# Sparse attention's dense tiles issued one step sooner (steps 2, 6, 10, ... in place of 3, 7, 11, ...)

**Profile.** How to read it: one execution, slowest core, us unless ns; L and a number is a source line. 1 busy time by engine, 2 the same in 40 slices (tenths; PEclk the granted TensorE clock), 3 DMA queues, 4 the chain that set the end, 5 groups by cost and what they waited for, 6 DMA issues and landing times.

```text
span 2098.0 us, 25710 instructions
## 1 busy us (share of the span) xinstructions
PE 2051.8 (98%) x10400; PEld 1664.5 (79%) x10400; DVE 1047.4 (50%) x1891; ACT 808.0 (39%) x1533; POOL 259.3 (12%) x331
## 2 busy tenths in 40 slices
PE   7999999999999999999999999999999999999998
PEld 7767788888888767788888888888666888888887
DVE  6375454334437475454334437746566355433443
ACT  5355452222224355443223235353456333322332
POOL 3124410000001114210000000000366000000000
PEclk9999999999999999999999999999999999999999
DMA  6433333333223322233233232433211324323331
GB/s 175 108 81 83 88 96 101 96 96 100 94 93 94 101 57 71 71 106 101 95 96 101 88 93 63 111 71 91 71 56 31 95 86 129 92 93 105 94 96 65
DMA packets 271706, 190.69 MB, mean 91 GB/s; under 512 B 19756, under 2 KB 241124, under 8 KB 271588
## 3 DMA queue, kind: packets, MB, share of 16 engines
q1 hardware_dynamic: 264080, 174.28, 28.5%
q0 software_dynamic: 7360, 14.72, 3.1%
q10 hardware_dynamic: 148, 0.04, 0.0%
HBM read 183.72 MB, written 4.24 MB: 90 GB/s over the span
## 4 chain that ended last, share of the span: by engine, by line
PE 89%; DVE 5%; ACT 4%; POOL 1%; issue 1%; ACTq 0%; DVEq 0%
PE bank L639 52%; PE bank L685 8%; PE bank L686 8%; PE bank L687 8%; PE bank L785 3%; PE bank L752 2%; PE bank L771 2%; DVE x_residual L1194 1%; PE bank L873 1%; DVE weights_hi_lo L1049 1%; ACT arena L1825 1%; PE bank L875 1%; PE bank L874 1%; PE bank L745 1%; PE bank L757 1%
## 5 line engine op out<-in xcount | busy, mean ns | idle before, releaser
L639 PE MATMUL bank<-h_features,weights_hi_lo 128*128 128x512 f32 (+1 forms) x5112 | 1112.9, 378 | 5.2 <-DVE weights_hi_lo L1049 3.0
L639 PEld LDWEIGHTS bank<-h_features,weights_hi_lo 128*128 128x128 f32 x5112 | 916.4, 189 | 187.0 <-DVE weights_hi_lo L1049 4.5
L1049 DVE TENSOR_TENSOR weights_hi_lo<-weights,weights_hi_lo 128x1024 fp32r<-128x1024 f32 (+2 forms) x337 | 395.6, 1178 | 490.7 <-ACT weights_hi_lo L1773 490.2
L1773 ACT ACTIVATE weights_hi_lo<-weights 128x1024 fp32r<-128x1024 f32 (+2 forms) x337 | 338.1, 1007 | 281.7 <-PE bank L687 247.5
L685 PE MATMUL bank<-weights_hi_lo,hidden 128*128 128x512 f32 x528 | 205.9, 390 | 0.0
L687 PE MATMUL bank<-weights_hi_lo,hidden 128*128 128x512 f32 x528 | 205.5, 389 | 0.0
L686 PE MATMUL bank<-weights_hi_lo,hidden 128*128 128x512 f32 x528 | 205.4, 389 | 0.0
L1882 ACT ACTIVATE arena<-arena 128x512 f32<-128x512 f32 x66 | 41.7, 632 | 270.3 <-DVE arena L1204 270.3
L2278 POOL TENSOR_SCALAR arena<-arena,row_stats 128x256 f32<-128x256 f32 (+5 forms) x140 | 128.5, 929 | 135.5 <-DVE row_stats L1122 73.1
L1204 DVE TENSOR_TENSOR arena<-bank,arena 128x512 f32<-128x512 f32 x66 | 69.5, 1053 | 119.1 <-PE bank L639 106.6
L1885 ACT ACTIVATE hidden<-arena 128x512 fp32r<-128x512 f32 x66 | 41.7, 632 | 217.8 <-DVE arena L1210 217.8
(11 more groups left out here) (371 smaller groups left out, 2124.8 us busy)
## 6 DMA issues: line engine op xcount, KB each, us to landing
weights<-in_w_in_dram SPq DMA_DIRECT2D x78, 512.0 KB, 4.0
weights<-in_w_gate_dram SPq DMA_DIRECT2D x66, 512.0 KB, 3.8
weights<-in_w_up_dram SPq DMA_DIRECT2D x66, 512.0 KB, 3.8
weights<-in_w_down_dram SPq DMA_DIRECT2D x60, 512.0 KB, 3.6
weights<-in_w_out_dram SPq DMA_DIRECT2D x24, 512.0 KB, 3.7
bias_rows<-decay_scratch POOLq DMA_DIRECT2D x16, 256.0 KB, 4.2
weights<-in_w_in_dram SPq DMA_DIRECT2D x13, 256.0 KB, 3.2
weights<-in_w_down_dram SPq DMA_DIRECT2D x12, 256.0 KB, 2.6
```

The lines of the kernel that those rows point to most:

```text
L639: last = e.matmul(out_ap, l, r, start=(j == 0), stop=(j == len(pairs) - 1))
L1049: e.tensor_tensor(pair_view(i, 1), raw_view(i), pair_view(i, 0).bitcast(F32), ALU.subtract).then_inc(done, tick(("split", i)))
L1773: e.activation(pair_view(i, 0), raw_view(i), ACT.Copy).then_inc(done, tick(("hi", i)))
```

**Starting point.**

- median of 3 runs: 2101.83 us (2099.67 to 2102.27)
- the profiled execution's own time: 2099.58 us
- its span in the trace: 2098.0 us
- mean granted TensorE clock: 0.996
- TensorE matmul busy, share of the span: 2051.8 us, 98%
- VectorE, ScalarE, GpSimd busy: 1047.4, 808.0, 259.3 us
- chain of waits that ended last, by engine: PE 89%, DVE 5%, ACT 4%, POOL 1%

**Reference program.**

```python
def nsa_mixer(q_in, kv_in, gate_in, pe_cmp, w_cmp1, w_cmp2, rel_bias):
    ...
    def block(i):
        ...
        lc = einsum('bgrqd,bgcd->bgrqc', qb, kc_) + table[:, :, rel_bucket(t[:, None] - cmp_end[None, :])]
        p_c = masked_softmax(lc, cmp_end[None, :] <= t[:, None])      # compressed keys, up to 31 columns
        o_c = einsum('bgrqc,bgcd->bgrqd', p_c, vc_)
        ...
        p_s = masked_softmax(ls, mask_s[:, :, None])                  # selected blocks, up to 512 columns
        p_w = masked_softmax(lw, mask_w)                              # window, up to 512 columns
        ...
        return gb[..., 0:1] * o_c + gb[..., 1:2] * o_s + gb[..., 2:3] * o_w
    ...

def second_block(...):
    ...
        y_m = mlstm_mixer(mq, mk, mv, mo, mi, mf, b_fgate[l], conv_qk[l], g_mlstm_head[l])
        y_n = nsa_mixer(nq, nkv, ngate, pe_cmp[l], w_cmp1[l], w_cmp2[l], rel_bias)
        ys = jnp.stack([y_m, y_n], axis=2)
        branch = jnp.einsum('btnw,nwd->btnd', ys, w_branch[l])
        gates = jax.nn.sigmoid(merge.reshape(B, T, N_BRANCH, D_MODEL))
        mixed = jnp.sum(gates * branch, axis=2)
        h = h + mixed @ w_out[l]
    ...
```

**Modification.** Each dense tile that is threaded into the sparse attention is issued one step sooner: branch products at 2, 10, 18, 26, 34, 42 in place of 3, 11, ..., 43, gates at 6, 14, 22, 30 in place of 7, 15, 23, 31, and the first late gate at 46 in place of 47; the late gates at 51 and 52 stay. The order of the tiles and of the weight slabs is as before, and the two slabs that were split at steps 1 and 2 are split at 0 and 1. With the tile at step 4k+2, TensorE makes the scores of step 4k+2 (384 columns), the tile, and then turns step 4k-1 (512 columns); before, it made the scores of step 4k+3, the tile, and then turned step 4k.

```diff
-LATE_GATE_AT = {47: 0, 51: 1, 52: 2}
+LATE_GATE_AT = {46: 0, 51: 1, 52: 2}
...
-GATE_AT = {7 + 8 * i: len(MLSTM_GATE_AT) + i for i in range(ND - len(MLSTM_GATE_AT))}
-BRANCH_AT = {3 + 8 * i: MERGED_EARLY + i for i in range(ND - MERGED_EARLY)}
+GATE_AT = {6 + 8 * i: len(MLSTM_GATE_AT) + i for i in range(ND - len(MLSTM_GATE_AT))}
+BRANCH_AT = {2 + 8 * i: MERGED_EARLY + i for i in range(ND - MERGED_EARLY)}
...
@@ vector_program, and the same in scalar_program
                 def fill(at):
-                    if at in (1, 2):
-                        splits(SLAB_AT["M", "compress", CMP_BLOCK - 8] + 2 + at)
+                    if at < 2:
+                        splits(SLAB_AT["M", "compress", CMP_BLOCK - 8] + 3 + at)
```

**Forecast.** TensorE, working nearly all the time, was taken as the bound, with only short idle stretches to win. The terms -2.5 + 1 + 0.8 + 2 gave about +1 us: 2102.5 us, range 2098.0 to 2106.5.

**Effect.** Run time stayed within half a per cent, up by 0.48%.

The changed kernel takes 2111.03 us (median of 5 runs, 2109.93 to 2112.87) against 2102.27 us before (5 runs, 2099.67 to 2103.96). The ratio is 1.0048, 95% interval 1.0036 to 1.0059: slower, and outside the forecast range. The profiled execution took 2111.03 us, with a span of 2109.4 us (2098.0 before).

The account below looks back on a forecast made before the run.

Parts of the forecast that it names:

- The waits of 0.71, 0.50 and 0.70 us ahead of the 512-column turns, and 0.6 us at step 46, will go.: TensorE's waits for GpSimd's scaling at steps 14, 22, 26 and 46 go: some 2.5 us off.
- the one at step 38: Wait of 0.71 us stays; GpSimd scales 384 and 512 columns back to back there, estimated at 0.8 us more.
- The copy of the 512-column step will hold up the next maxima and the normalisers of 384 columns: On VectorE, delaying 4k+3's maxima and 4k+2's normalisers; turns of 384 columns wait a few tenths each, 1 us in all.
- The way to end slower that the prediction named: 384-column turns wait 0.5 us in eleven groups, the end loses 3 us: 2108 us; slower overall had chance 0.17.
- At the end GpSimd scales the last two steps with no tile beside it: Steps 46 and 47: GpSimd's 2.73 us and twice 1.56 us run without a tile; 2 us of new waiting.
- The wait of 2.36 us at the start may go or stay.: Start wait, left unchanged in the sum; winning it could give about 2098 us.

Follow-up runs that it names:

- the first of these two runs: Changed kernel with the normalisers of a tile's own step made ahead of the tile's split and the copies on VectorE: 2108.57 us, ratio to before 1.0027.

**Why the prediction was wrong.**

The forecast was no change: about 1 us more, 2102.5 us in a range up to 2106.5 us. Measured were 2111.03 us for 2102.27 us, ratio 1.0048 (1.0036 to 1.0059).

**Main cause.** The move brought other work behind each tile, and the order of the other engines' queues let that work hold up what TensorE needs next. A tile now stands at a step of 384 columns (4k+2 in the count of steps), and directly behind it TensorE makes the 512-column scores of the next step. VectorE takes the maxima of those scores before it makes the three small normalisers of the tile's own step, though these were ready in the middle of the tile; so GpSimd, which scales the rows by them, began late (3.2 us behind the tile at step 30, after 4.53 us idle). TensorE then waited at the 384-column turns and the value products behind them: 9.6 us over eight groups, 1.6 us at the same places before. The same order delayed GpSimd before the change, too, but there more of TensorE's work stood between its start and the turn that needs its rows. Start of GpSimd's rows and of that turn, before (tile at step 31) and changed (tile at step 30):

```profile
1578.54 1.56 POOL L2278 TENSOR_SCALAR arena<-arena,row_stats 128x512 f32<-128x512 f32 x1 [1.65 <-DVE row_stats L1122]
1581.04 0.66 PE L771 MATMUL bank<-shape_consts,arena 128*128 128x128 f32 x4
```

```profile
1580.47 4.00 POOL L2278 TENSOR_SCALAR arena<-arena,row_stats 128x384 f32<-128x384 f32 x3 [4.53 <-DVE row_stats L1122]
1581.86 0.52 PE L771 MATMUL bank<-shape_consts,arena 128*128 128x128 f32 x3 [0.28 <-POOL arena L2278]
```

That is 2.5 us before, and 1.1 us in the changed kernel (1.39 us with the wait of 0.28 us).

Behind it lay a second order: the use of a tile's result (2.0 us on ScalarE for a gate, 0.7 us on VectorE for a branch product) follows the tile by one step, so it moved along, to a place ahead of the copies for the next value products. Four runs on the changed kernel's order of TensorE show both (TensorE's waits are those at the 384-column turns and the value products behind them, one execution each):

| kernel | us | these waits, us |
|---|---|---|
| changed | 2111.03 | 9.6 |
| normalisers made ahead of the maxima and copies | 2108.57 | 7.9, all at the value products |
| results used one step later | 2107.60 | 8.7, all at the turns |
| both | 2098.64 | 0.9 |

With both, and the tiles where the change put them, the kernel is some 12 us faster than the changed one. Neither cure alone gives much, because each order hides behind the other; in the run with the normalisers alone, lower clocks took a part as well (two tiles 2.1 and 1.4 us longer).

The Trainium skill says of the queues (PSUM — Partial Sum Buffer, section "Engine vs sequencer instructions"): those of ScalarE, VectorE and GpSimd are strictly first in, first out. The trace agrees: the exponentials of step 30 ended at 1574.3 us and the three small instructions that use them began at 1579.82 us, with VectorE idle for 1.97 us in between.

Step by step:

- *The waits of 0.71, 0.50 and 0.70 us ahead of the 512-column turns, and 0.6 us at step 46, will go.* Right. All four are gone, 2.5 us together; the one at step 38 grew from 0.71 to 0.91 us, where 0.8 us more was estimated.
- *The copy of the 512-column step will hold up the next maxima and the normalisers of 384 columns, so these turns may wait a few tenths each, estimated at 1 us in all.* This is the step that failed. That the normalisers would be late was right. The size was not: the seven groups ahead of the end waited 0.6 to 1.5 us each, 8.3 us for 1.6 us before, so 6.7 us more where 1 us was estimated. And the copy was the wrong thing to price: at four of the eight tiles VectorE copies nothing there (the step turned behind them has 31 columns, not 512), and at all of them the 512-column maxima come last. What was left out is that TensorE has only 1.1 us of other work between GpSimd's start and the turn, that GpSimd needs 1.24 us for the first row of 384 columns, that TensorE mostly meets each of the two rows with a wait of its own, and that the value products can wait again behind.
- *The way to end slower that the prediction named: 0.5 us at the 384-column turns in each of eleven groups and 3 us at the end, 2108 us.* It pointed at the right place. There are eight such groups, not eleven (the other tiles stand at steps of 23 columns), and they waited 1.2 us each on average.
- *At the end GpSimd scales the last two steps with no tile beside it: 2 us.* Right in size: 0.59, 0.67, 0.18 and 0.89 us, 2.3 us of waits. It is not the main cause: the late gate moved alone gave 2102.60 us, ratio 1.0007 (0.9998 to 1.0016, which holds 2 us as well as nothing), and the other tiles moved without it 2107.06 us, over half of the loss.
- *The use of a tile's result* was not in the prediction. It follows the tile by one step in the code, so it moved too; in the changed kernel it shows as 1.4 us of waits at the value products, and as 7.9 us once the turns no longer wait.
- *The wait of 2.36 us at the start may go or stay.* It stayed, as 0.53 and 1.65 us.
- *TensorE's clock* was not in the prediction. In the profiled execution of the changed kernel work was slower at the lower clock ahead of step 8 (mean granted clock 0.77 from 1486 to 1508 us, 0.84 before; about 0.9 us by the lengths of the rows there, an estimate) and again at step 46. Late in the attention of the changed kernel, granted clock of two stretches of 4 us (us, PE busy, PEclk, DMA share, GB/s), then the rows there:

```profile
1612.00:1616.00 4.00, 3.15 (x18) 0.76 0.07 19
1616.00:1620.00 4.00, 4.00 (x17) 0.82 0.00 0
```

```profile
1613.84 1.39 PE L785 MATMUL bank<-arena 128*64 128x256 f32 x8
1615.16 1.65 PE L752 MATMUL bank<-arena 64*128 64x384 f32 x4
1616.74 6.08 PE L639 MATMUL bank<-h_features,weights_hi_lo 128*128 128x512 f32 x24
```

The same three took 0.87, 0.92 and 5.76 us at step 22 of that execution, so 1.6 us were lost here.

The sum, from the trace: 2.5 us of waits gone; 6.7 us more at the 384-column turns, 2.3 us at the end, 0.2 us at step 38, 0.9 us at a wait in the merge, and 1.6 and about 0.9 us of lower clock. That is 10.1 us of the 11.4 us by which the profiled span grew; 0.4 us came in ahead of the attention, and the rest was not traced to a place.

That the new place of the tile helps once both orders are mended is not shown: the kernel before with early normalisers took 2095.72 us (ratio to the kernel before 0.9976, 0.9966 to 0.9986), the changed one with both cures 2098.64 us (0.9986, 0.9977 to 0.9995). The two intervals overlap, so the runs don't tell these two kernels apart.

**What to carry to other kernels.**

When filler work moves by a step in a software pipeline, list for every other engine what its queue holds between the inputs it has and the first instruction that needs the filler to end: whatever small, ready instruction stands behind that one now waits for the whole filler. Move the consumers deliberately, too; a "one step behind" rule carries them along. And where one cure gives nearly nothing, look at which wait took its place before dropping it: here two cures of 2 to 4 us each gave 12 us together.

**What the runs showed of the hardware.**

```profile
1559.77 1.55 PE L785 MATMUL bank<-arena 128*64 128x256 f32 x8 [1.30 <-ACT arena L1841]
...
1561.81 5.16 PE L639 MATMUL bank<-mlstm_features,weights_hi_lo 128*128 128x512 f32 x12
```

```profile
1556.00:1560.00 4.00, 2.69 (x26) 0.95 0.00 0
1560.00:1564.00 4.00, 4.00 (x17) 0.50 0.43 133
```

In the same execution a wait of 1.75 us ahead of the value products of another group left the next branch tile at 3.04 us. And in the changed kernel with the late gate put back at 47 there was as much idle time in a stretch of 4 us, in two pieces, and the clock stayed at 1.00 (us, then PE, PEld, DVE, ACT and POOL busy, PEclk):

```profile
1612.00:1616.00 4.00, 2.61 (x18) 1.41 (x18) 2.86 (x16) 2.72 (x10) 4.00 (x4) 1.00 0.25 76
```

So idle time alone does not tell when the clock falls; what else decides it was not tried. The Trainium skill (TensorE: Matmul & The Clock Gate, Part 1) says that the clock is set by how busy the engine has been of late; the fall in the first of these two runs agrees with it, and the second run shows that a stretch as idle need not bring it down.
